# A ring of six modulation tiles in the first half, three of its slots lent by the ring of raw weights

## The chip, the cores and the metric

The kernel runs on the 8 cores of one Trainium2 chip. Every core runs the same program on its own 128 tokens (and on what these depend on) and reads all weights. The time is that of the slowest core, in microseconds (us).

## The reference

A trunk of two layers over 1024 tokens of width 1024, in float32. Each sub-layer is normed and modulated: shift, scale and gate are `silu(c)` times a large matrix, of which the kernel reads 14 x 1024 rows.

```
c_act = silu(c)
for l in range(2):
    sh1, sc1, g1, sh2, sc2, g2 = split(c_act @ ada_w[l] + ada_b[l], 6)
    h = rmsnorm(x) * (1 + sc1) + sh1
    # layer 0: gated linear recurrence; q, f, i, g = split(h @ w_in, 4), decay log_f from f, value i
    # layer 1: attention in a window of 128 tokens with sinks, over one k and v made after layer 0
    x = x + g1 * mixer(h)
    h = rmsnorm(x) * (1 + sc2) + sh2
    x = x + g2 * (square(relu(h @ mlp_w1[l])) @ mlp_w2[l])
return rmsnorm(x)
```

## The kernel before

**Two streams from memory.** SyncE's queue loads the weights in units of 128 x 1024 float32 (512 KB) in the order of their use: `f0`, `i0`, `f1`, `i1` (4 units each: gates and values of heads 0 to 3, then of 4 to 7), then `q`, `g`, `out` (8 each), and the rest. They go through seven slots of `raw`; unit u waits until the low part of unit u - 7 is made. GpSimd's queue loads the modulation matrix in 112 tiles of the same size. The first 16 come through SyncE. The others go through the three slots of `ada_raw`: tile t waits on `ada_done`, which counts the tiles that VectorE has read, until tile t - 3 is done.

**What each unit goes through.** ScalarE makes a high part `w_hi` (L506, `hi_upto`), VectorE the low part `w_lo` as the difference (L847, `lo_upto`). Both have five slots (`SPLIT`), freed by TensorE. TensorE multiplies high by high, low by high and high by low.

**What each modulation tile goes through.** One VectorE instruction multiplies the tile by `silu(c)` and sums the row (L854, `ada_tile`). `modulations(n)` takes the next n tiles at a fixed place of VectorE's order: `ADA_GATES` gives them for the gate stage of each half g, `(0, 3, 2)` and `(12, 8, 3)`: ahead of the first gate tile, after the fourth, after the eighth. `ADA_VALUES` gives them beside the eight value tiles, `(1, 3, 3, 3, 4, 4, 4, 3)`. These are the 78 tiles 16 to 93; 94 (`ADA_BEFORE`) and later come in the second projection of layer 0's MLP and at the queries of layer 1.

**The stage around the change**, for g = 0 and 1: eight gate tiles (TensorE); ScalarE takes |z|, exp, ln of them (L561, L563, L571); VectorE makes log f and the key's exponent (L951, L955) and sums over later tiles (`later`, L940); ScalarE makes the keys of the own tokens (L576) and the decayed keys (L583); then eight value tiles. In each group VectorE makes four low parts for the next group ahead of the eighth value tile, and four ahead of its fifth gate tile. TensorE's second gate group does six tiles ahead of its first sums over later tiles, which want the keys of L576. After the values come transposes of keys, then eight query tiles, each followed by sums over spans of tokens (`span_sums`), which want `spans` (loaded by SyncE at L443, converted by ScalarE at L651) and the split log gates (`lf_split`, L647 and L1039).

SyncE's queue is in order: masks ahead of unit 8, spans ahead of unit 21.

Of the kernel before, what the change touches and what calls it, by code (L numbers as in the profile page):

```python
# [19 lines left out]
T = 1024  # L20
# [5 lines left out]
OWN0 = T - OWN  # L26
# [16 lines left out]
UNIT = 1024  # L43
RAW, SPLIT = 7, 5
ADA_SLOTS = 3

EXTRA_GROUPS = (5, ADA_SLOTS, 1, 2, 1)
EXTRA = sum(EXTRA_GROUPS)
ADA_TILES = 14 * KT
ADA_FIRST = 2 * KT  # L50
# [2 lines left out]
    ((0, 3, 2), (12, 8, 3)), (1, 3, 3, 3, 4, 4, 4, 3), (0,) * KT, (3, 3, 2, 2, 2, 2, 0, 0), (2, 2))  # L53
ADA_BEFORE = ADA_TILES - sum(ADA_W2) - sum(ADA_Q1)
assert ADA_FIRST + sum(map(sum, ADA_GATES)) + 2 * sum(ADA_VALUES) + sum(ADA_QUERIES) == ADA_BEFORE
BATCH = 4
GATES_TOGETHER = TILES

# [13 lines left out]
PARTS = {}  # L72
# [8 lines left out]
ENDS = dict(f0=4, i0=4, f1=4, i1=4, q=1, g=1, out=1, w1=1, w2=4, kv=1, sq=4, so=8, m1=4, m2=32)  # L81

FIRST_EXTRA = N_UNITS - EXTRA


OWN_AT = dict(q=0, g=8, out=16, w1=24, w2=56, kv=64)
# [24 lines left out]
def build(nc, xT, weights, ada, cbc_in, cols, consts_in, spans_in, masks_in, fin_in, out):  # L111
# [3 lines left out]
    with ctx:  # L115
# [116 lines left out]
        bank = [banks2[i // 2][:, (i % 2) * BANK:(i % 2 + 1) * BANK] for i in range(8)]  # L232


        masks_in_sem, masks_set = sem("masks_in"), sem("masks_set")
        spans_in_sem, spans_done, rs_step, on_done = (sem(n) for n in ("spans_in", "spans_done", "rs_step", "on_done"))
        lfh_done, lfl_done = sem("lfh_done"), sem("lfl_done")
        c_in, cols_in, ones_set = sem("c_in"), sem("cols_in"), sem("ones_set")
        const_in, ada_in = sem("const_in"), [sem(f"ada_in{s}") for s in range(ADA_SLOTS)]
        first_in = [sem(f"first_in{k}") for k in range(KT)]  # L240
        first_mod, first_gain = sem("first_mod"), sem("first_gain")
        x_in = [sem(f"x_in{k}") for k in range(KT)]
# [15 lines left out]
        a_zero, sco_ready, sch_ready, mo_done, mh_done = (sem(n) for n in ("a_zero", "sco_ready", "sch_ready", "mo_done", "mh_done"))  # L258
        o_ready, o_done, osq_done, osum_ready, rs_done = (sem(n) for n in ("o_ready", "o_done", "osq_done", "osum_ready", "rs_done"))
        og_done, ohi_done, o_split = sem("og_done"), sem("ohi_done"), sem("o_split")  # L260
        xo_in, xs_done = sem("xo_in"), sem("xs_done")
        nsq_done, nsum_ready, nms_done, nrb_done = (sem(n) for n in ("nsq_done", "nsum_ready", "nms_done", "nrb_done"))
        nxn_done, nhi_done, nh_ready = (sem(n) for n in ("nxn_done", "nhi_done", "nh_ready"))
        r_done, rhi_done, hid_ready = sem("r_done"), sem("rhi_done"), sem("hid_ready")
# [9 lines left out]
        m_ready, mr_done, mq_done, mt_ready, mhi_done, mhid = (  # L274
            sem(n) for n in ("m_ready", "mr_done", "mq_done", "mt_ready", "mhi_done", "mhid"))
        fms_done = sem("fms_done")
        fin_in_sem, out_done = sem("fin_in"), sem("out_done")

        block = ctx.enter_context(nc.Block())

# [39 lines left out]
        def raw_place(u):  # L320

            if u >= FIRST_EXTRA:
                i, at = extra_group(u)
                return extra_places[i][:, at, :]
            return raw[:, u % RAW, :]

        def wait_raw(eng, u):

            if u >= FIRST_EXTRA:
                eng.wait_ge(extra_in[extra_group(u)[0]], 16)  # L330
            else:
                eng.wait_ge(raw_in[u % RAW], 16 * (u // RAW + 1))

        def wait(eng, s, v):

# [35 lines left out]
        def square_place(k):  # L371

            return (sq_all[:, 0, :], sq_all[:, 1, :], rb_all[:, :], hf_all[:, 1, :])[k % 4]

        def ada_place(a):

            if a < 8:
                return ada_h[:, a, :]
            return {11: ada_z[:, 0, :], 12: ada_z[:, 1, :], 13: ada_lo[:, :],
                    14: sq_all[:, 1, :], 15: ada_hi[:, :]}.get(a, ada_raw[:, a % ADA_SLOTS, :])  # L380

        def value_tile(n, gc):

# [14 lines left out]
        @block.sync  # L398
        def _(eng):

            def first_ada(a):
                eng.dma_start(ada_place(a), ada[a]).then_inc(first_in[a // 2], 16)

            def unit(u):

                wait(eng, lo_done, u - RAW + 1)
                eng.dma_start(raw_place(u), weights[u]).then_inc(raw_in[u % RAW], 16)

            def last_units():

                eng.wait_ge(pa_free, OWN_AT["kv"] + 4)
                eng.wait_ge(ada_done, ADA_TILES)
                u = FIRST_EXTRA
                for i, (place, n) in enumerate(zip(extra_places, EXTRA_GROUPS)):
                    if place in (raw_hq, raw_xq):
                        eng.wait_ge(q_ready, 2)
                    eng.dma_start(place[:, :, :], weights[u:u + n].rearrange("u p n -> p u n")).then_inc(extra_in[i], 16)
                    u += n

            for k in range(KT):  # L420
                eng.dma_start(x_all[:, k, :], xT[k]).then_inc(x_in[k], 16)  # L421
                if k == 5:
                    eng.dma_start(cact[:, 0, :], cbc_in).then_inc(c_in, 16)
            eng.dma_start(vecs[:, :], cols).then_inc(cols_in, 16)
            for a in range(ADA_FIRST):
                if a == 6:
                    eng.dma_start(consts[:, :], consts_in).then_inc(const_in, 16)
                if a == 14:
                    eng.wait_ge(sums_done, 1)
                if a in (2, 4, 8, 12):  # L430
                    unit((2, 4, 8, 12).index(a))
                first_ada(a)
            for u in range(4, FIRST_EXTRA):
                if u == PARTS["so"] + RAW:
                    last_units()
                if u == 8:

                    eng.wait_ge(h_ready, KT)
                    eng.dma_start(stage[:, :], masks_in).then_inc(masks_in_sem, 16)
                if u == PARTS["q"] + SPLIT:  # L440

                    wait(eng, kt_done, GROUPS * (TILES - 1))
                    eng.dma_start(spans_raw[:, :], spans_in).then_inc(spans_in_sem, 16)  # L443
                unit(u)
            wait(eng, f_step, 6)
            eng.dma_start(out, y1[:, :]).then_inc(out_done, 16)
            eng.wait_ge(out_done, 16)

        @block.gpsimd
        def _(eng):  # L450
# [4 lines left out]
            def own_start():  # L455

                eng.wait_ge(kt_done, GROUPS * (TILES - 1))
                eng.wait_ge(s_step, GROUPS * (TILES - 1))
                eng.memset(a_own[:, :, :], 0.0)
                eng.memset(a_halo[:, :, :], 0.0).then_inc(a_zero, 1)  # L460

                eng.wait_ge(o_done, GROUPS)
                eng.wait_ge(o_ready, GROUPS)
                eng.dma_start(x[:, :, :], xT[:, :, OWN0:T].rearrange("k p n -> p k n")).then_inc(xo_in, 16)


            for t in range(ADA_FIRST, ADA_TILES):
                eng.wait_ge(ada_done, max(11, t - ADA_SLOTS + 1))
                eng.dma_start(ada_place(t), ada[t]).then_inc(ada_in[t % ADA_SLOTS], 16)  # L469
                if t == ADA_FIRST + ADA_SLOTS - 1:  # L470
                    eng.wait_ge(masks_in_sem, 16)
                    eng.tensor_copy(masks[:, :], stage[:, :]).then_inc(masks_set, 1)
                if t == ADA_BEFORE + ADA_SLOTS - 1:
                    own_start()
# [1 line left out]
            wait(eng, pa_free, OWN_AT["kv"])  # L476
            eng.memset(pT1[HALO:P, :, :], 0.0)
            eng.memset(va[HALO:P, 1, :], 0.0).then_inc(a_zero, 1)
            eng.dma_start(fin[:, :], fin_in).then_inc(fin_in_sem, 16)

            eng.wait_ge(a_zero, 2)
            for a in range(4):
# [11 lines left out]
        def _(eng):  # L494
# [23 lines left out]

            for k in range(KT):
                if k == KT - 1:  # L520
                    eng.wait_ge(c_in, 16)
                    eng.activation(hf_all[:, 0, :], cact[:, 0, :], ACT.Sigmoid).then_inc(c_sig, 1)
                eng.wait_ge(x_in[k], 16)
                wait(eng, sq_sum if k % 2 else sq_used, k // 2 - 1)
                eng.activation(square_place(k), x_all[:, k, :], ACT.Square).then_inc(sq_done, 1)
# [23 lines left out]
            for g in range(GROUPS):  # L549
# [49 lines left out]
                gate_logs(1)  # L599
                for n in range(TILES):  # L600
                    if n == TILES - 1:
                        hi_upto(PARTS[f"i{g}"] + 3 + SPLIT)
                    vi = g * TILES + n
                    eng.wait_ge(v_ready, vi + 1)
                    if n == 0:
                        eng.wait_ge(masks_set, 1)
                    if 0 < n < TILES - 1:

                        wait(eng, s_step, g * (TILES - 1) + (n - 1 if n > 2 else 0))
                    eng.activation(value_tile(n, gc), value_bank(g, n), ACT.Copy).then_inc(v_done, 1)  # L610
                    if n in (1, 3):
                        decayed_keys(n + 3)
                        decayed_keys(n + 4)
# [33 lines left out]
                eng.activation(lf_split[hd % 2][:, 0, :, :], lf67[:, :, hd * P:(hd + 1) * P], ACT.Copy)\  # L647
                   .then_inc(lfh_done, 1)

            eng.wait_ge(spans_in_sem, 16)  # L650
            eng.activation(spans[:, :], spans_raw[:, :], ACT.Copy).then_inc(spans_done, 1)  # L651
            log_f_hi(0)
            log_f_hi(1)
# [185 lines left out]
        def _(eng):  # L839
# [31 lines left out]
            def modulations(n):  # L871

                for a in range(ada_at[0], min(ada_at[0] + n, ADA_TILES)):
                    eng.wait_ge(ada_in[a % ADA_SLOTS], 16 * ((a - ADA_FIRST) // ADA_SLOTS + 1))
                    ada_tile(a, a)
                    ada_at[0] = a + 1
                    if a % KT == KT - 1:
# [50 lines left out]
            for g in range(GROUPS):  # L928
# [35 lines left out]
                for n in range(TILES):  # L964
# [2 lines left out]
                        eng.wait_ge(s_step, g * (TILES - 1) + 1)  # L967
                        eng.tensor_copy(s_o[:, 4 * g:4 * g + 4, :], heads4(halo_bank(g), P)).then_inc(u_out, 1)
                    if n == TILES - 1:
                        lo_upto(u0 + 3 + SPLIT)  # L970
                    if n == 2:
                        sum_later(6)
                        sum_later(7)
# [140 lines left out]

            for d in range(KT):
                if d == 0:
                    eng.wait_ge(xo_in, 16)
                stream(OWN_AT["out"] + d, d, G1, 0)
                lo_upto(PARTS["out"] + d + SPLIT)
            rms(0)  # L1120
# [139 lines left out]
            lo_upto(N_UNITS - 1)  # L1260
            stream1(1)
            eng.wait_ge(fr_done, 2)
            eng.wait_ge(fin_in_sem, 16)
            eng.scalar_tensor_tensor(out=y1[:, :], in0=xt[:, :], scalar=stat[:, 5, 0:1], in1=fin[:, :],
                                     op0=ALU.mult, op1=ALU.mult).then_inc(f_step, 2)

# [528 lines left out]
```

## Time and profile before

| | |
|---|---|
| median of 3 runs | 798.85 us (798.32 to 799.55) |
| the profiled execution | 796.95 us |
| its span, slowest core (core 5) | 795.2 us |
| spans of cores 0 to 7 | 795.0, 779.6, 790.5, 791.4, 793.2, 795.2, 791.6, 791.6 us |
| busy on core 5 | TensorE 658.6, VectorE 575.1, ScalarE 404.6, GpSimd 68.7 us |

The profile is of one execution, and its rows are of core 5 unless they say otherwise; times in it count from the start of the span. Engines: PE is TensorE, DVE is VectorE, ACT is ScalarE, POOL is GpSimd, SP is SyncE. L847 is line 847 of the kernel; L1270 is a helper that all matmuls go through. PEclk is the clock granted to TensorE, as a share of full speed.

### The profile page before, as it was taken

To read this page: it belongs to the slowest core of one execution; us is meant where nothing else is said; L and a number is where in the kernel's file an instruction comes from. 1 tells how busy PE (TensorE), PEld (TensorE's weight loads), DVE (VectorE), ACT (ScalarE), POOL (GpSimd) and SP (SyncE) were. 2 spreads that over 40 slices of the span, in tenths; PEclk is the share of its full clock that TensorE was granted. 3 is DMA by queue.
4 is the path that set the end of the run, shared out by engine and by line. 5 is a ranking of instruction groups with operands and counts; after the bars stand their busy time and mean duration, and the time that the engine had idled before them with its cause. 6 is when DMAs were issued, how large, how long until landed. Compare 5 with 4: busy or idle time off the path is not lost.

```text
span 795.2 us, 9583 instructions; the slowest of 8 cores (779.6 to 795.2 us)
## 1 busy us (share of the span) xinstructions
PE 658.6 (83%) x3520; PEld 561.0 (71%) x3520; DVE 575.1 (72%) x914; ACT 404.6 (51%) x602; POOL 68.7 (9%) x116
## 2 busy tenths in 40 slices
PE   3299689969489985988888799999996848699995
PEld 1078457858267774987777799999996636488774
DVE  1896486464777457569657899988879585689885
ACT  4663771124252151861256566655446556678772
POOL 0001002211121122000000000001100121000000
PEclk9589899989799995999799899999997979799998
DMA  8995178777674878533013478789995687699930
GB/s 259 335 304 170 30 216 234 230 226 229 211 227 149 257 259 278 191 132 108 27 40 103 132 214 224 231 253 314 336 317 181 183 262 232 191 279 338 326 121 26
DMA packets 45486, 166.50 MB, mean 209 GB/s; under 512 B 4944, under 2 KB 5072, under 8 KB 45440
## 3 DMA queue, kind: packets, MB, share of 16 engines
q1 hardware_dynamic: 31280, 114.24, 45.9%
q0 software_dynamic: 14160, 51.65, 20.7%
q8 instruction: 28, 0.46, 0.3%
q14 instruction: 18, 0.15, 0.1%
HBM read 165.35 MB, written 0.52 MB: 209 GB/s over the span
## 4 chain that ended last, share of the span: by engine, by line
PE 28%; DMA 24%; DVE 22%; issue 20%; ACT 4%; SPq 1%; POOL 1%; DVEq 0%; ACTq 0%; POOLq 0%
PE bank L1270 27%; DMA ada_raw<-in_ada 20%; DVE ada_raw L854 6%; DVE w_lo L847 4%; DMA ada_h<-in_ada 2%; DVE e_b L991 2%; DMA raw<-in_weights 2%; ACT w_hi L506 1%; DVE bank L955 1%; POOL p_b L485 1%; DVE lf_ring L951 1%; DVE later L940 1%; DVE ada_h L854 1%; SPq L421 1%; DVE a_own L1025 1%
## 5 line engine op out<-in xcount | busy, mean ns | idle before, releaser
L847 DVE TENSOR_TENSOR w_lo<-raw,w_hi 128x1024 fp32r<-128x1024 f32 x176 | 211.4, 1220 | 31.5 <-ACT w_hi L506 30.8
L1270 PE MATMUL bank<-w_hi,h 128*128 128x512 f32 x640 | 206.7, 405 | 27.2 <-DVE h L395 13.7
L506 ACT ACTIVATE w_hi<-raw 128x1024 fp32r<-128x1024 f32 x176 | 184.5, 1056 | 53.6 <-DMA raw<-in_weights 34.0
L854 DVE CUSTOM_DVE_ANT_0 ada_raw<-ada_raw,cact 128x1024 f32<-128x1024 f32 x99 | 119.7, 1223 | 81.8 <-DMA ada_raw<-in_ada 81.4
L1270 PEld LDWEIGHTS bank<-w_hi,h 128*128 128x128 f32 x640 | 121.7, 193 | 58.0 <-issue 18.5
L1270 PE MATMUL bank<-w_lo,h 128*128 128x512 f32 x320 | 127.4, 398 | 0.0
L1270 PE MATMUL bank<-hl,w_hi 128*128 128x384 f32 x288 | 88.6, 377 | 9.2 <-DVE hl L1104 9.2
L469 POOL DMA_DIRECT2D ada_raw<-in_ada x96 | 51.7, 539 | 468.2 <-DVE ada_sum L854 465.1
L1270 PE MATMUL bank<-hl,w_lo 128*128 128x192 f32 x288 | 74.8, 260 | 0.0
L1270 PE MATMUL bank<-hid,w_hi 128*128 128x384 f32 x256 | 72.9, 359 | 0.0
L1270 PEld LDWEIGHTS bank<-w_lo,h 128*128 128x128 f32 x320 | 61.6, 192 | 13.9
L1270 PEld LDWEIGHTS bank<-hl,w_hi 128*128 128x128 f32 x288 | 56.3, 196 | 11.2 <-issue 9.8
L1270 PE MATMUL bank<-hid,w_lo 128*128 128x192 f32 x256 | 64.1, 250 | 0.0
L1270 PEld LDWEIGHTS bank<-hl,w_lo 128*128 128x128 f32 x288 | 57.8, 201 | 0.0
L621 ACT ACTIVATE t_b<-bank 128x192 f32<-128x192 f32 x68 | 22.3, 328 | 60.4 <-PE bank L1270 60.3
L1270 PEld LDWEIGHTS bank<-hid,w_lo 128*128 128x128 f32 x256 | 48.9, 191 | 0.0
L1270 PEld LDWEIGHTS bank<-hid,w_hi 128*128 128x128 f32 x256 | 48.0, 188 | 0.0
L1270 PE MATMUL bank<-h,w_hi 128*128 128x384 f32 x128 | 42.6, 394 | 6.2 <-ACT spans L651 3.2
L1270 PE MATMUL bank<-w_hi,hid 128*128 128x512 f32 x128 | 40.2, 395 | 2.9 <-DVE w_lo L847 2.9
L610 ACT ACTIVATE v_ring<-bank 128x512 f32<-128x512 f32 x12 | 7.2, 597 | 67.0 <-PE bank L1270 67.0
L1270 PE MATMUL bank<-h,w_lo 128*128 128x192 f32 x128 | 34.2, 267 | 0.0
L1270 PEld LDWEIGHTS bank<-h,w_hi 128*128 128x128 f32 x128 | 26.8, 210 | 7.4 <-DVE qg L979 3.7
(234 smaller groups left out, 978.1 us busy)
## 6 DMA issues: line engine op xcount, KB each, us to landing
raw<-in_weights SPq DMA_DIRECT2D x176, 512.0 KB, 7.8
ada_raw<-in_ada POOLq DMA_DIRECT2D x96, 512.0 KB, 5.4
x_all<-in_xT SPq DMA_DIRECT2D x8, 512.0 KB, 10.3
ada_h<-in_ada SPq DMA_DIRECT2D x8, 512.0 KB, 18.5
raw_h<-in_weights SPq DMA_DIRECT2D x1, 2560.0 KB, 12.8
ada_raw<-in_ada SPq DMA_DIRECT2D x3, 512.0 KB, 19.0
ada_raw<-in_weights SPq DMA_DIRECT2D x1, 1536.0 KB, 16.9
ada_z<-in_ada SPq DMA_DIRECT2D x2, 512.0 KB, 19.3
```

Source lines behind the costliest of these rows:

```text
L421: eng.dma_start(x_all[:, k, :], xT[k]).then_inc(x_in[k], 16)
L469: eng.dma_start(ada_place(t), ada[t]).then_inc(ada_in[t % ADA_SLOTS], 16)
L485: eng.tensor_tensor(p_b[:, m, :], p_b[:, m, :], stat[:, 7, m].rearrange("p (s o) -> p s o", o=1) .broadcast_to([P, 4, KEYS]), ALU.mult).th ...
L506: eng.activation(w_hi[:, v % SPLIT, :], raw_place(v), ACT.Copy).then_inc(hi_done, 1)
L621: eng.activation(t_b[:, i % 2, :], product_bank(i)[:, OWN:2 * OWN], ACT.Copy).then_inc(pa_t, 1)
L847: eng.tensor_tensor(w_lo[:, v % SPLIT, :], raw_place(v), w_hi[:, v % SPLIT, :].bitcast(f32), ALU.subtract).then_inc(lo_done, 1)
L854: eng.tensor_tensor_reduce(out=ada_place(a), in0=ada_place(a), in1=cact[:, 0, :], scale=1.0, scalar=0.0, op0=ALU.mult, op1=ALU.add, accum_ ...
L940: eng.tensor_tensor(later[:, n % 2, :], later[:, (n - 1) % 2, :], log_f(n - 1, gc), ALU.add).then_inc(later_done, 1)
L951: eng.scalar_tensor_tensor(out=f, in0=gate_bank(g, n), scalar=0.0, in1=f, op0=ALU.min, op1=ALU.subtract).then_inc(lf_done, 1)
L955: eng.tensor_tensor(gate_bank(g, n), gate_bank(g, n), f, ALU.subtract).then_inc(lnk_done, 1)
L991: ins = eng.tensor_tensor(spans4[:, :, :, side, :], spans4[:, :, :, side, :], src[:, :, :, side, :], ALU.mult)
L1270: return eng.matmul(o, a, b, start=start, stop=stop, skip_group_check=loose)
```

## The change

Up to the end of the value projections the raw weights use slots 0 to 3 alone, and slots 4 to 6 hold modulation tiles, so that their ring has six slots. From unit `PARTS["q"]` (16) the raw ring has seven slots again, counted anew, and from tile 94 the modulation ring has three. The first unit in each lent slot (units 20, 21, 22) waits until the last tile in it (91, 92, 93) has been read. In the second half, g = 1, the fourth part made ahead of the eighth value tile (unit 20) is left for the loop of the query tiles (`+ SPLIT - g`). The masks' conversion on GpSimd stands behind the issue of the sixth tile instead of the third. To have semaphores for the new slots, three loads of SyncE (c, masks, spans) share `tables_in`, and two of GpSimd (x, the final gain) share `x_fin_in`.

```diff
+LENT = 3
+RAW_EARLY = RAW - LENT
+def ada_slot(t):
+    return (t - ADA_FIRST) % (ADA_SLOTS + LENT) if t < ADA_BEFORE else (t - ADA_BEFORE) % ADA_SLOTS
+def ada_turn(t):
+    return sum(1 for a in range(ADA_FIRST, t + 1) if ada_slot(a) == ada_slot(t))
+def ada_before(t):
+    return max([a + 1 for a in range(ADA_FIRST, t) if ada_slot(a) == ada_slot(t)], default=0)
...
+def raw_slot(u):
+    return u % RAW_EARLY if u < PARTS["q"] else (u - PARTS["q"]) % RAW
+def raw_turn(u):
+    return sum(1 for v in range(u + 1) if raw_slot(v) == raw_slot(u))
+def raw_before(u):
+    return max([v + 1 for v in range(u) if raw_slot(v) == raw_slot(u)], default=0)
...
-            return raw[:, u % RAW, :]
+            return raw[:, raw_slot(u), :]
...
-                eng.wait_ge(raw_in[u % RAW], 16 * (u // RAW + 1))
+                eng.wait_ge(raw_in[raw_slot(u)], 16 * raw_turn(u))
...
+        def ada_ring(a):
+            s = a % ADA_SLOTS if a < ADA_FIRST else ada_slot(a)
+            return ada_raw[:, s, :] if s < ADA_SLOTS else raw[:, RAW_EARLY + s - ADA_SLOTS, :]
...
-                wait(eng, lo_done, u - RAW + 1)
-                eng.dma_start(raw_place(u), weights[u]).then_inc(raw_in[u % RAW], 16)
+                wait(eng, lo_done, raw_before(u))
+                if raw_before(u) == 0 and u >= PARTS["q"]:
+                    last = max(t for t in range(ADA_BEFORE) if ada_slot(t) == ADA_SLOTS + raw_slot(u) - RAW_EARLY)
+                    eng.wait_ge(ada_done, last + 1)
+                eng.dma_start(raw_place(u), weights[u]).then_inc(raw_in[raw_slot(u)], 16)
...
-                    eng.dma_start(spans_raw[:, :], spans_in).then_inc(spans_in_sem, 16)
+                    eng.dma_start(spans_raw[:, :], spans_in).then_inc(tables_in, 16)
...
-                eng.wait_ge(ada_done, max(11, t - ADA_SLOTS + 1))
-                eng.dma_start(ada_place(t), ada[t]).then_inc(ada_in[t % ADA_SLOTS], 16)
-                if t == ADA_FIRST + ADA_SLOTS - 1:
-                    eng.wait_ge(masks_in_sem, 16)
+                eng.wait_ge(ada_done, max(11, ada_before(t)))
+                eng.dma_start(ada_place(t), ada[t]).then_inc(ada_in[ada_slot(t)], 16)
+                if t == ADA_FIRST + ADA_SLOTS + LENT - 1:
+                    eng.wait_ge(tables_in, 32)
...
-                        hi_upto(PARTS[f"i{g}"] + 3 + SPLIT)
+                        hi_upto(PARTS[f"i{g}"] + 3 + SPLIT - g)
...
-            eng.wait_ge(spans_in_sem, 16)
+            eng.wait_ge(tables_in, 48)
...
-                    eng.wait_ge(ada_in[a % ADA_SLOTS], 16 * ((a - ADA_FIRST) // ADA_SLOTS + 1))
+                    eng.wait_ge(ada_in[ada_slot(a)], 16 * ada_turn(a))
...
-                        lo_upto(u0 + 3 + SPLIT)
+                        lo_upto(u0 + 3 + SPLIT - g)
```

## Rows read from the trace of the kernel before

**Rows 1.** The page, part 4: the chain that ended last, by line.

```profile
PE bank L1270 27%; DMA ada_raw<-in_ada 20%; DVE ada_raw L854 6%; DVE w_lo L847 4%; DMA ada_h<-in_ada 2%; DVE e_b L991 2%; DMA raw<-in_weights 2%; ACT w_hi L506 1%; DVE bank L955 1%; POOL p_b L485 1%; DVE lf_ring L951 1%; DVE later L940 1%; DVE ada_h L854 1%; SPq L421 1%; DVE a_own L1025 1%
```

**Rows 2.** Waits of VectorE, 85 to 345 us, core 5: total, times, longest.

```profile
DVE ada_raw L854 <- DMA ada_raw<-in_ada: 70.2, 41, 5.9
```

**Rows 3.** Waits of TensorE, same stretch and core.

```profile
PE bank L1270 <- ACT k L576: 17.8, 2, 11.4
PE bank L1270 <- DVE w_lo L847: 12.1, 4, 7.3
```

**Rows 4.** Timeline of TensorE: start us, us; in brackets the idle before.

```profile
117.06 1.02 PE L1270 MATMUL bank<-later,consts 128*128 128x512 f32 x2
...
170.37 1.22 PE L1270 MATMUL bank<-w_hi,h 128*128 128x512 f32 x2 [7.35 <-DVE w_lo L847]
...
214.73 1.19 PE L1270 MATMUL bank<-lf,consts 128*128 128x512 f32 x1 [11.44 <-ACT k L576]
...
235.18 0.73 PE L1270 MATMUL bank<-w_hi,h 128*128 128x512 f32 x2 [2.27 <-DVE w_lo L847]
...
296.96 0.66 PE L1270 MATMUL bank<-h,w_hi 128*128 128x384 f32 x1 [3.24 <-ACT spans L651]
...
311.38 1.19 PE L1270 MATMUL bank<-spans,lf_split 128*128 128x512 f32 x2 [9.86 <-DVE lf_split L1039]
```

**Rows 5.** Timeline of VectorE.

```profile
114.89 0.68 DVE L940 TENSOR_TENSOR later<-later,lf_ring 128x512 f32<-128x512 f32 x1
...
244.34 1.22 DVE L854 CUSTOM_DVE_ANT_0 ada_raw<-ada_raw,cact 128x1024 f32<-128x1024 f32 x1
...
307.02 1.22 DVE L854 CUSTOM_DVE_ANT_0 ada_raw<-ada_raw,cact 128x1024 f32<-128x1024 f32 x1
```

**Rows 6.** Timeline of ScalarE.

```profile
102.48 3.89 ACT L506 ACTIVATE w_hi<-raw 128x1024 fp32r<-128x1024 f32 x4
...
156.73 1.06 ACT L506 ACTIVATE w_hi<-raw 128x1024 fp32r<-128x1024 f32 x1 [1.75 <-PE bank L1270]
...
196.26 1.33 ACT L571 ACTIVATE lf_ring<-lf_ring,ones_m 128x512 f32<-128x512 f32 x2
...
291.18 1.06 ACT L506 ACTIVATE w_hi<-raw 128x1024 fp32r<-128x1024 f32 x1 [0.30 <-PE bank L1270]
...
295.26 1.45 ACT L651 ACTIVATE spans<-spans_raw 128x1472 fp32r<-128x1472 f32 x1
```

**Rows 7.** Line 469, GpSimd's issues: ns min/median/max; us to landing.

```profile
L469 POOL DMA_DIRECT2D ada_raw<-in_ada x96: 528/537/737, 62.3 to 630.4; - x96
...
DMA to landing us min/median/max: 3.6/5.4/12.5
```

**Rows 8.** Engines by stretch: busy us; last PEclk, DMA share, GB/s.

```profile
115.00:169.00 54.00, 48.02 (x230) 37.52 (x228) 32.04 (x55) 12.51 (x17) 12.38 (x23) 0.98 0.74 215
...
530.00:596.00 66.00, 66.00 (x464) 66.00 (x464) 53.82 (x74) 33.58 (x43) 7.42 (x14) 1.00 1.00 317
```

**Rows 9.** The same view right behind two waits of TensorE.

```profile
170.40:173.10 2.70, 2.70 (x7) 2.12 (x8) 2.70 (x3) 0.00 (x0) 0.00 (x0) 0.50 0.65 121
...
297.00:301.50 4.50, 4.50 (x16) 4.17 (x16) 2.92 (x8) 0.32 (x2) 1.08 (x2) 0.50 0.79 308
```

**Rows 10.** SyncE's loads to landing: weights at 101.7 to 108.2, and spans.

```profile
DMA to landing us min/median/max: 6.2/7.1/7.6
...
L443 SPq DMA_DIRECT2D spans_raw<-in_spans x1: 327/327/327, 266.3 to 266.3; - x1
...
DMA to landing us min/median/max: 6.6/6.6/6.6
```

**Rows 11.** Core 0: waits of TensorE, 85 to 345 us.

```profile
PE bank L1270 <- ACT k L576: 15.3, 2, 8.9
PE bank L1270 <- DVE lf_split L1039: 12.3, 1, 12.3
PE bank L1270 <- DVE w_lo L847: 9.0, 4, 6.2
```

More of the change, by code:

```diff
@@ L232, in build @@
         bank = [banks2[i // 2][:, (i % 2) * BANK:(i % 2 + 1) * BANK] for i in range(8)]
-        masks_in_sem, masks_set = sem("masks_in"), sem("masks_set")
-        spans_in_sem, spans_done, rs_step, on_done = (sem(n) for n in ("spans_in", "spans_done", "rs_step", "on_done"))
+        tables_in, masks_set = sem("tables_in"), sem("masks_set")
+        spans_done, rs_step, on_done = (sem(n) for n in ("spans_done", "rs_step", "on_done"))
         lfh_done, lfl_done = sem("lfh_done"), sem("lfl_done")
-        c_in, cols_in, ones_set = sem("c_in"), sem("cols_in"), sem("ones_set")
-        const_in, ada_in = sem("const_in"), [sem(f"ada_in{s}") for s in range(ADA_SLOTS)]
+        cols_in, ones_set = sem("cols_in"), sem("ones_set")
+        const_in, ada_in = sem("const_in"), [sem(f"ada_in{s}") for s in range(ADA_SLOTS + LENT)]
         first_in = [sem(f"first_in{k}") for k in range(KT)]
@@ L260, in build @@
         og_done, ohi_done, o_split = sem("og_done"), sem("ohi_done"), sem("o_split")
-        xo_in, xs_done = sem("xo_in"), sem("xs_done")
+        x_fin_in, xs_done = sem("x_fin_in"), sem("xs_done")
         nsq_done, nsum_ready, nms_done, nrb_done = (sem(n) for n in ("nsq_done", "nsum_ready", "nms_done", "nrb_done"))
@@ L276, in build @@
         fms_done = sem("fms_done")
-        fin_in_sem, out_done = sem("fin_in"), sem("out_done")
+        out_done = sem("out_done")
         block = ctx.enter_context(nc.Block())
@@ L379, in ada_place @@
             return {11: ada_z[:, 0, :], 12: ada_z[:, 1, :], 13: ada_lo[:, :],
-                    14: sq_all[:, 1, :], 15: ada_hi[:, :]}.get(a, ada_raw[:, a % ADA_SLOTS, :])
+                    14: sq_all[:, 1, :], 15: ada_hi[:, :]}.get(a, ada_ring(a))
         def value_tile(n, gc):
@@ L422, in _ @@
                 if k == 5:
-                    eng.dma_start(cact[:, 0, :], cbc_in).then_inc(c_in, 16)
+                    eng.dma_start(cact[:, 0, :], cbc_in).then_inc(tables_in, 16)
             eng.dma_start(vecs[:, :], cols).then_inc(cols_in, 16)
@@ L438, in _ @@
                     eng.wait_ge(h_ready, KT)
-                    eng.dma_start(stage[:, :], masks_in).then_inc(masks_in_sem, 16)
+                    eng.dma_start(stage[:, :], masks_in).then_inc(tables_in, 16)
                 if u == PARTS["q"] + SPLIT:
                     wait(eng, kt_done, GROUPS * (TILES - 1))
-                    eng.dma_start(spans_raw[:, :], spans_in).then_inc(spans_in_sem, 16)
+                    eng.dma_start(spans_raw[:, :], spans_in).then_inc(tables_in, 16)
                 unit(u)
@@ L463, in own_start @@
                 eng.wait_ge(o_ready, GROUPS)
-                eng.dma_start(x[:, :, :], xT[:, :, OWN0:T].rearrange("k p n -> p k n")).then_inc(xo_in, 16)
+                eng.dma_start(x[:, :, :], xT[:, :, OWN0:T].rearrange("k p n -> p k n")).then_inc(x_fin_in, 16)
             for t in range(ADA_FIRST, ADA_TILES):
-                eng.wait_ge(ada_done, max(11, t - ADA_SLOTS + 1))
-                eng.dma_start(ada_place(t), ada[t]).then_inc(ada_in[t % ADA_SLOTS], 16)
-                if t == ADA_FIRST + ADA_SLOTS - 1:
-                    eng.wait_ge(masks_in_sem, 16)
+                eng.wait_ge(ada_done, max(11, ada_before(t)))
+                eng.dma_start(ada_place(t), ada[t]).then_inc(ada_in[ada_slot(t)], 16)
+                if t == ADA_FIRST + ADA_SLOTS + LENT - 1:
+                    eng.wait_ge(tables_in, 32)
                     eng.tensor_copy(masks[:, :], stage[:, :]).then_inc(masks_set, 1)
@@ L478, in _ @@
             eng.memset(va[HALO:P, 1, :], 0.0).then_inc(a_zero, 1)
-            eng.dma_start(fin[:, :], fin_in).then_inc(fin_in_sem, 16)
+            eng.dma_start(fin[:, :], fin_in).then_inc(x_fin_in, 16)
             eng.wait_ge(a_zero, 2)
@@ L520, in _ @@
                 if k == KT - 1:
-                    eng.wait_ge(c_in, 16)
+                    eng.wait_ge(tables_in, 16)
                     eng.activation(hf_all[:, 0, :], cact[:, 0, :], ACT.Sigmoid).then_inc(c_sig, 1)
@@ L1116, in _ @@
                 if d == 0:
-                    eng.wait_ge(xo_in, 16)
+                    eng.wait_ge(x_fin_in, 16)
                 stream(OWN_AT["out"] + d, d, G1, 0)
@@ L1262, in _ @@
             eng.wait_ge(fr_done, 2)
-            eng.wait_ge(fin_in_sem, 16)
+            eng.wait_ge(x_fin_in, 32)
             eng.scalar_tensor_tensor(out=y1[:, :], in0=xt[:, :], scalar=stat[:, 5, 0:1], in1=fin[:, :],
```

## The prediction

> **What bounds the kernel now.** I read the page's chain of what ended last. After TensorE (27%), its largest share is the loading of modulation tiles, `ada_raw<-in_ada`, with 20% of the span [rows 1]. So the question was where somebody waits for VectorE's modulations. The waits between 85 and 345 us say it: VectorE sits 70.2 us in that stretch waiting for tiles [rows 2], and TensorE, which does not read these tiles, waits there for ScalarE's keys (17.8 us in two waits) and for the low parts of the weights (12.1 us in four) [rows 3]. The timeline of TensorE shows the places [rows 4]: 7.35 us at 170.4, 11.44 us at 214.7, 2.27 us at 235.2, 3.24 us at 297.0 and 9.86 us at 311.4.
>
> Three of them are VectorE arriving late from its modulations. The first low part is out at 170.3, one subtraction of 1.2 us after VectorE took it up [rows 4], though ScalarE had its high part by 157.8 (156.73 + 1.06) [rows 6]. The keys for which TensorE waits until 214.7 need the logs, which were there by 197.6 (196.26 + 1.33) [rows 6], two short instructions of VectorE (L951, L955) and one exponential: some 13 us of that are VectorE still at its twelve tiles. Its last three tiles begin at 307.0, and only behind them it splits the log gates (L1039), for which TensorE waits until 311.4 [rows 4, 5].
>
> Why VectorE is late: a tile costs it 1.22 us, and its next transfer starts only when the tile three before has been read [rows 5, 7]. A transfer needs 5.4 us at the median from issue to landing [rows 7], so three slots give at best a tile each 1.8 us, and the wait for the slot and the issue come on top. Over 115 to 169 us it is 24 tiles in 54 us, 2.25 us each. The DMA engines are busy 74% of that stretch at 215 GB/s, so fully busy they would move 290 GB/s; later in the kernel they do move 317 GB/s at a share of 1.00 [rows 8]. A tile of 524,288 bytes takes 1.81 us at 290 and 1.65 us at 317.
>
> **The change, part by part.**
>
> *Six slots.* Does VectorE then come in time? I go through the phases with the slower 1.81 us.
> First values: from 115.5 [rows 5], 24 tiles (2 + 22) lie ahead of the low parts. Six are there at the start, 18 x 1.81 = 32.6 plus 4 for the first landing gives 152. The high part comes at 157.8 [rows 6], so 5.8 us are to spare. The stall of 7.35 us goes.
> Second gates: when VectorE is through with the low parts (about 163), 15 tiles (3 + 12) lie ahead of the gate's first tile. Six are there. The other nine share the engines with four weight units whose loads start at 160: 13 x 1.81 = 23.5, plus 3 for the first landing, gives 186.5. With the 7.35 us and the clock (below) taken out, ScalarE's logs come at 197.6 - 8.8 = 188.8. Spare 2.3 us. TensorE itself reaches these sums at 203.3 - 8.8 = 194.5 and the keys can be there by about 192.6. The 11.44 us go.
> Then 8 tiles ahead of the low parts of the second values, six of them there: about 204. TensorE takes these values up at 232.9 today (235.18 - 2.27) and at 211.3 with the two long stalls and their clock out (7.35 + 11.44 + 2.8 = 21.6); the high part comes some 5 us ahead of that, as at 157.8 for 163.0 [rows 4, 6], and the subtraction must begin 1.2 us ahead. Needed between 206 and 210. The 2.27 us go.
> Second values: 25 tiles ahead of the low parts, the first at 244.3 today [rows 5] and at 220.4 with the 23.9 us of stalls and clock out. 19 x 1.81 = 34.4 plus 4 is 259. The high parts, the last of four at 291.2 [rows 6] and so the first 4.1 earlier, come at 263.2.
>
> *The clock.* After each of the two long stalls TensorE runs at a granted clock of 0.50 (1.2 of 2.4 GHz) for 2.7 us [rows 9]. The same work takes half of that at full clock: 1.4 us each, 2.8 together.
>
> *The raw ring of four.* Units 4 to 7 now follow the low parts 0 to 3, and are wanted only at 102 us and later; nothing is lost. Unit 8 is another matter. ScalarE converts units 5 to 8 in one go from 102.48 [rows 6], so it wants unit 8 at about 105.4. Its slot is that of unit 4, whose low part ends at 101.7: SyncE's next load is issued there, and loads from that place land in 7.1 us at the median (6.2 to 7.6) [rows 10]. So unit 8 comes at 108.8, 3.4 us late. Behind it in ScalarE's order stand the last gate tile's exponential, the logs of tiles 4 to 7 and the first value copies. Behind the logs VectorE makes the `later` sum of tile 5, and TensorE wants it at 117.1 [rows 4]; now it is ready at 115.5 [rows 5], then at 118.9. Price 1.8 us; bounds 0 (the unit lands in 4 us) and 4.
>
> *The spans behind the lent slots.* Unit 20 waits for tile 91 (ada_done 92), and in SyncE's order the load of the spans comes behind it. TensorE starts the query and gate tiles only with the spans converted. Today they are issued at 266.3, 29 us ahead of ScalarE's copy, and cost 3.24 us only because ScalarE reaches them late [rows 4, 6, 10]. New, told in today's clock of that place: ScalarE's fourth high part ran at 291.2 [rows 6]; it is now the third, from 289.8, that matters, since only three are left here. Its low part ends at 292.1, tile 91 at 293.3, then unit 20 and the spans. They land in 6.6 us today [rows 10] and ScalarE's copy takes 1.45 [rows 6]: about 301.6 against today's 296.9, 4.7 us lost. Bounds: the quickest tile landed in 3.6 us [rows 7], so at least 1.7 lost; with a landing of 10 us, 8 lost. The query tile ahead of the first span sums takes 4.5 us at clock 0.50 [rows 9], so these begin at 306.1 and not at 311.4: the 9.86 us shrink by 5.2 net. The work behind meets a warmer clock, for which I take 1.0 (0 to 2.5).
> ScalarE and VectorE convert unit 20 in the loop of the query tiles, together with 21; both wait there today, so nothing.
>
> *The merged semaphores* and the masks' place behind the sixth tile: the masks are converted at about 78 and wanted at 111; nothing.
>
> *A rule against it.* GpSimd's 96 issues take 528 to 737 ns, median 537 [rows 7], while VectorE works beside them. By the Trainium skill, SBUF — State Buffer, section "SBUF: two separate sides", a transfer issued from GpSimd can be starved of its descriptors while VectorE runs an instruction that holds the shared port pair, 620 ns becoming about 3100. By that page, as an estimate, a tile would come each 3.1 us, and slots would not help. By that rule the issues would show it; the trace does not agree.
>
> *Sum on core 5* (profiled execution 796.95 us, span 795.2): 7.35 + 11.44 + 2.27 + 5.2 + 2.8 + 1.0 - 1.8 = 28.3.
> *The other cores* waited less. Core 0, span 795.0, has 15.3 us for the keys (longest 8.9, the rest stays), 9.0 us for low parts (2.5 stay, as on core 5, where 12.1 - 7.35 - 2.27 = 2.5) and 12.3 for the log split [rows 11, 3]. It gains 8.9 + 6.5 + (12.3 - 4.7) + 2.8 + 1.0 - 1.8 = 25.0, and ends at 770.0 where core 5 ends at 766.9. The slowest core counts, so 25. I take off 0.5 for small waits left. Everything behind 311 us hangs on TensorE, and weight loads follow what VectorE frees, so the shift is kept to the end. 24.5 off the median of 798.85 gives 774.3; off the profiled execution, which is 1.9 below that median, it gives 772.5.
>
> **Rivals.**
> 1. *The transfers do not keep up* when eight cores draw harder in this stage. For it: single landings of 12.5 us [rows 7]. Against it: 317 GB/s later in the kernel [rows 8]. If a tile goes on costing 2.25 us, the phases end at 115.5 + 40.5 + 4 = 160, at 160 + 29.3 + 3 = 192.3 and at 220.4 + 42.8 + 4 = 267.2, so 2, 3 and 4 us late: of 24.5 some 15 are left, 784. At 2.6 us each it is 8, 8 and 11, and next to nothing is left in the first stalls, 795. I give 780 to 795.
> 2. *The spans land late*, 12 us or more after the issue, as weight loads do when the engines are full. 5.4 us more: 780.
> 3. *The six slots do nothing*, because what is issued by GpSimd goes no faster with six under way than with three (the page's rule above is one such mechanism). Then the costs stand alone. Tile 91 ends at 308.2 as now [rows 5], the spans come 8.2 us later at 316.4, and the query tile ends at 320.9 instead of 311.4: 9.5 + 1.8 = 11 slower, 810. It decides from the point where tile 91 comes less than 9.5 us earlier than today. Against it: with three under way a tile lands in 5.4 us and the engines still have a quarter of their time free [rows 7, 8]; that is a lack of requests, not of engines.
>
> **How the numbers follow.** Forecast 0.67 (own range 770 to 779), rival 1 0.14, rival 2 0.12, rival 3 0.05, rest 0.02. Predicted 774.3; range 769 to 786, which leaves out rival 3 and the worse half of rival 1. A measurement of this kernel tells a change of about 0.2% from none. All cases but rival 3 and the rest are faster: 0.94, same 0.01, slower 0.05.
>
> **What would show it.** VectorE's wait for tiles up to 311 us falls from 70 to about 30, with new waits for ScalarE's high parts and logs. TensorE: keys 17.8 to 6.4, low parts 12.1 to about 2.5, a wait for the spans grown from 3.2 to about 8, none for the log split, and a new one of 1 to 2 us near 118. ScalarE waits some 3 us for unit 8 near 105. GB/s in 115 to 169 rises from 215 to about 290 while tiles are wanted. Wrong would be: waits for keys that stay (the rate), or a query stage that starts over 10 us behind the last value tile (the spans).

## The result and the profile after

The changed kernel takes 773.93 us at the median, against 799.55 us for the kernel before in runs alternating with it: ratio 0.9685, 95% interval 0.9645 to 0.9724. The prediction was 774.3 us, range 769 to 786. The spread between executions is wider than before: 769.84 to 778.56 us. (Single executions of most of these kernels ran some per cent longer, with a lower granted clock on part of the cores; ratios, intervals and ranges of times leave them out, here and below, while medians do not.)

The profiled execution is the slowest of these, 778.56 us, its slowest core core 2 with 776.7 us. The spans of the eight cores are 758.3, 770.1, 776.7, 755.9, 759.2, 772.3, 758.4 and 768.8. Before, seven of the eight lay within 5 us.

The chain that ended last, by line; the loading of modulation tiles had 20% in it [rows 1]:

```profile
PE bank L1307 48%; DMA raw<-in_weights 6%; DMA ada_raw<-in_ada 4%; DVE w_lo L884 3%; DVE e_b L1028 2%; DVE ada_raw L891 1%; DMA spans_raw<-in_spans 1%; ACT w_hi L543 1%; POOL p_b L522 1%; DVE bank L992 1%; SPq L458 1%; DVE a_own L1062 1%; DVE xn L1145 0%; DVE lf_ring L988 0%; DVE hl L1141 0%
```

Waits of VectorE, 85 to 330 us, core 2 (total us, times, longest). The tiles now have two names, for the own and the lent slots, and together cost 12.3 us, where they cost 70.2 on core 5 before [rows 2]. VectorE now waits for ScalarE's high parts instead: it is through with its tiles ahead of them.

```profile
DVE w_lo L884 <- ACT w_hi L543: 26.6, 16, 6.5
...
DVE raw L891 <- DMA raw<-in_ada: 7.2, 14, 1.2
DVE ada_raw L891 <- DMA ada_raw<-in_ada: 5.1, 9, 1.1
```

Waits of TensorE in the same stretch:

```profile
PE bank L1307 <- ACT spans L688: 8.9, 1, 8.9
PE bank L1307 <- ACT k L613: 6.4, 1, 6.4
PE bank L1307 <- DVE w_lo L884: 2.5, 2, 1.5
PE bank L1307 <- DVE qg L1016: 2.3, 2, 1.8
PE bank L1307 <- DVE later L977: 1.7, 1, 1.7
PE bank L1307 <- DVE bank L992: 1.0, 1, 1.0
```

The keys cost 6.4 us and no longer 17.8, the low parts 2.5 and not 12.1 [rows 3]. (The waits for `qg` are not new: before, they came 18 us or more later, so that this window held few of them.) Of the five stalls in [rows 4] the three for late modulations and the one for the log split are gone on every core. The spans' grew from 3.2 to between 6.5 and 10.3 us, and two small ones are new: the later sum, 0.7 to 1.7 us on all eight cores, and the sum ahead of it (L992), 0.2 to 1.8 us on five of them. Between 122 us and the end of the value projections TensorE waits for nobody, on any core.

Here are the two new small ones in TensorE's timeline of core 5, and then what the granted clock does behind them, in the view by stretch of the same core (PEclk is the third figure from the end):

```profile
116.65 1.12 PE L1307 MATMUL bank<-lf_ring,consts 128*128 128x512 f32 x2 [1.26 <-DVE bank L992]
121.21 1.13 PE L1307 MATMUL bank<-later,consts 128*128 128x512 f32 x2 [1.72 <-DVE later L977]
```

```profile
122.00:135.00 13.00, 13.00 (x56) 10.66 (x56) 11.61 (x22) 1.29 (x2) 4.84 (x9) 0.74 0.79 218
```

Their cause is unit 8. ScalarE waits for it, here on core 2:

```profile
ACT w_hi L543 <- DMA raw<-in_weights: 4.5, 1, 4.5
```

And the rate on core 2, over the first stretch of [rows 8] and the one behind it (last two figures: share of the DMA engines, GB/s). By core it is 246 to 294 GB/s in the first and 271 to 292 in the second:

```profile
115.00:169.00 54.00, 51.27 (x235) 39.78 (x234) 41.32 (x68) 15.52 (x23) 12.92 (x24) 0.97 0.75 252
169.00:215.00 46.00, 46.00 (x196) 36.34 (x195) 36.92 (x64) 19.16 (x29) 12.37 (x23) 1.00 0.89 292
```

A tile now lands 7.5 us after its issue (median) and not 5.4 [rows 7]. That fits transfers that queue on the DMA engines, where before the engines waited for requests. GpSimd's issue itself still takes 537 ns:

```profile
L506 POOL DMA_DIRECT2D raw<-in_ada x39: 537/537/547, 58.4 to 260.4; - x39
...
DMA to landing us min/median/max: 4.1/7.5/12.5
```

### The profile page after: what moved, and what is told of

Read it like the earlier page. It is cut to its first block, busy times and chain, and to the rows that moved or that the text cites. A ratio compares the mean times of both kernels' runs of the same rounds, so it can differ in the third digit from the quotient of the medians.

```text
span 776.7 us, 9583 instructions; the slowest of 8 cores (755.9 to 776.7 us)
## 1 busy us (share of the span) xinstructions
PE 661.1 (85%) x3520; PEld 565.6 (73%) x3520; DVE 575.8 (74%) x914; ACT 405.7 (52%) x602; POOL 68.7 (9%) x116
## 4 chain that ended last, share of the span: by engine, by line
PE 49%; issue 19%; DVE 15%; DMA 10%; ACT 4%; POOL 1%; SPq 1%; ACTq 0%; DVEq 0%; POOLq 0%
PE bank L1307 48%; DMA raw<-in_weights 6%; DMA ada_raw<-in_ada 4%; DVE w_lo L884 3%; DVE e_b L1028 2%; DVE ada_raw L891 1%; DMA spans_raw<-in_spans 1%; ACT w_hi L543 1%; POOL p_b L522 1%; DVE bank L992 1%; SPq L458 1%; DVE a_own L1062 1%; DVE xn L1145 0%; DVE lf_ring L988 0%; DVE hl L1141 0%
## 5 line engine op out<-in xcount | busy, mean ns | idle before, releaser
L891 DVE CUSTOM_DVE_ANT_0 ada_raw<-ada_raw,cact 128x1024 f32<-128x1024 f32 x60 | 72.1, 1222 | 17.5 <-DMA ada_raw<-in_ada 16.8
L506 POOL DMA_DIRECT2D ada_raw<-in_ada x57 | 30.8, 540 | 349.4 <-DVE ada_sum L891 349.4
L891 DVE CUSTOM_DVE_ANT_0 raw<-raw,cact 128x1024 f32<-128x1024 f32 x39 | 46.6, 1222 | 7.4 <-DMA raw<-in_ada 7.2
L1307 PE MATMUL bank<-h,w_hi 128*128 128x384 f32 x128 | 40.8, 382 | 11.8 <-ACT spans L688 8.9
## 6 DMA issues: line engine op xcount, KB each, us to landing
ada_raw<-in_ada SPq DMA_DIRECT2D x3, 512.0 KB, 17.8
```

Of the source, the lines that this page charges most:

```text
L506: eng.dma_start(ada_place(t), ada[t]).then_inc(ada_in[ada_slot(t)], 16)
L891: eng.tensor_tensor_reduce(out=ada_place(a), in0=ada_place(a), in1=cact[:, 0, :], scale=1.0, scalar=0.0, op0=ALU.mult, op1=ALU.add, accum_ ...
L1307: return eng.matmul(o, a, b, start=start, stop=stop, skip_group_check=loose)
```

## Experiments

All were timed in five rounds against the kernel before, on the same chip as the others of their group; the ratio to it is the measure, as medians drift by some us from chip to chip.

**The changed kernel again**, beside the first group and beside the third.

> The changed kernel once more, beside the variants, so that they are compared on one chip. Theory: 774 us, ratio 0.968 to the kernel before, TensorE without a wait between 122 us and the last value tile on every core. The rival, that part of the gain was one lucky chip or run, expects a ratio nearer 1, above 0.975.

Measured 770.81 us, ratio 0.9697 (0.9668 to 0.9726). The gain stands, and no core has a wait between the later sum near 120 us and the spans.

> The changed kernel, on the same chip and beside the same runs of the kernel before as the next one. Expected ratio 0.969.

Measured 773.74 us, ratio 0.9671 (0.9642 to 0.9700).

**The costs alone.** The raw ring of four and the waits of units 20 to 22 stay, the modulation ring keeps three slots:

```diff
-    return (t - ADA_FIRST) % (ADA_SLOTS + LENT) if t < ADA_BEFORE else (t - ADA_BEFORE) % ADA_SLOTS
+    return (t - ADA_FIRST) % ADA_SLOTS
...
-                    last = max(t for t in range(ADA_BEFORE) if ada_slot(t) == ADA_SLOTS + raw_slot(u) - RAW_EARLY)
+                    last = ADA_BEFORE - LENT + raw_slot(u) - RAW_EARLY
...
-                if t == ADA_FIRST + ADA_SLOTS + LENT - 1:
+                if t == ADA_FIRST + ADA_SLOTS - 1:
```

> The raw ring keeps its four early slots, and units 20 to 22 keep their waits for tiles 91 to 93, but the modulation tiles stay in their three slots; the lent slots are empty. Theory (the gain is the deeper ring, the two costs stand beside it): all five stalls of before are back, unit 8 is late for 1.8 us, and the spans' load waits for tile 91: 9.5 + 1.8 = 11 us above the kernel before, 811 us. Rival (part of the gain came from loading fewer weights early, with less on the DMA engines): not slower than before, 795 to 800 us.

Measured 802.29 us against 795.86, ratio 1.0094 (1.0061 to 1.0127): slower by somewhat under 1%, so without the deeper ring the change loses. Waits of TensorE, 85 to 330 us, core 7:

```profile
PE bank L1307 <- ACT spans L688: 19.6, 1, 19.6
PE bank L1307 <- ACT k L613: 15.9, 2, 9.5
PE bank L1307 <- DVE w_lo L884: 9.6, 4, 6.1
PE bank L1307 <- DVE later L977: 1.7, 1, 1.7
PE bank L1307 <- DVE bank L992: 1.6, 1, 1.6
```

The stalls of before are back and the spans have taken the log split's place. The loss is 7.5 us (0.94% of 799), not the 11 of the theory. On core 5 SyncE issues the spans at 302.2, so tile 91 ended near 302 and not at 308.2 as before. In 244 to 302 us that core loads 25 tiles and one weight unit, where the kernel before loads 24 tiles, three units and the spans. That fewer other transfers are what brings the tiles sooner is read from these counts; no run varied them alone.

**Both costs away, the lent slots left empty**, to see whether anything else of the layout counts: the edit above with the two that follow.

> The run with the costs alone, with both of them taken away as well: a raw ring of four whose three lent slots stay empty, three modulation slots, the spans ahead of unit 20 and unit 8 later. Theory (the deeper ring is the whole gain, the two costs the whole price): as the kernel before, 0.995 to 1.000. It may be a little faster, since units 13 to 22 are loaded later and leave the DMA engines to the tiles: tile 91 came about 6 us earlier in the run with the costs alone. Rival (a raw ring of four has a price of its own, or loading fewer weights early is itself a gain): above 1.005 or below 0.99.

Measured 796.77 us against 799.35, ratio 0.9972 (0.9948 to 0.9996). So the smaller raw ring costs nothing by itself, and neither do the shared semaphores. All of the gain needs the deeper ring: the same ring filled (both costs away, 764.11 us, below) is 32.7 us faster on the same chip.

**The spans first.** Their load stands one place earlier in SyncE's queue, ahead of unit 20.

```diff
-                if u == PARTS["q"] + SPLIT:
+                if u == PARTS["q"] + SPLIT - 1:
```

> The changed kernel with the spans' load one place earlier in SyncE's queue, ahead of unit 20 and so ahead of its wait for tile 91. Theory: TensorE's wait for the spans falls to the 3.2 us of before, 3.3 to 7 us less than in the changed kernel by core, and the rest stays: 769 us. Rival (the wait only moves on, to unit 20 or to the split log gates): TensorE waits as long a little later, 773 to 775.

Measured 764.38 us, ratio 0.9604 (0.9581 to 0.9628), 7.4 us (0.93%) below the changed kernel beside it, where the theory had 5. The wait for the spans is 3.24 us on all eight cores, and none takes its place. The rival is out.

**Unit 8 later.** In the first half its two parts are made with the next four, not in the gate stage.

```diff
-                hi_upto(PARTS[f"f{g}"] + 3 + SPLIT)
+                hi_upto(PARTS[f"f{g}"] + 2 + SPLIT + g)
...
-                        lo_upto(PARTS[f"f{g}"] + 3 + SPLIT)
+                        lo_upto(PARTS[f"f{g}"] + 2 + SPLIT + g)
```

> The changed kernel, with unit 8 left out of the parts made in the first gate stage (high part and low part alike) and made with the next four ahead of the eighth value tile. Theory: the waits of TensorE near 117 us (0.2 to 1.8 us for L992, 1.2 to 1.7 for the later sum) go, and with them the clock of 0.50 into which two of the eight cores fell behind them (0.74 and 0.87 over 122 to 135 us); the spans' wait stays. The typical core gains 2 to 3 us, the slowest 3 to 6: ratio 0.963 to 0.966 to the kernel before, against 0.9697 of the changed kernel. Rival (the slowest core is made by something else, the spans' landing of 4.8 or 7.5 us): 1 us or less, ratio 0.968.

Measured 765.80 us, ratio 0.9634 (0.9600 to 0.9668). The changed kernel was not timed on this chip. Its ratios on the others are 0.9685, 0.9697 and 0.9671, so that the gain is 3 to 5 us, with intervals that touch or overlap. The traces show the cause: the waits for L992 and the later sum are gone on all eight cores, and the granted clock over 122 to 135 us is 1.00 on all eight. All waits of TensorE over 1 us, 85 to 300 us, core 5:

```profile
PE bank L1307 <- ACT spans L688: 8.6, 1, 8.6
PE bank L1307 <- ACT k L613: 6.4, 1, 6.4
PE bank L1307 <- DVE w_lo L884: 2.5, 1, 2.5
```

**Both together**, in two groups.

> Both costs taken away: the spans ahead of unit 20, and unit 8 later. Theory (the two costs are separate and add up): 0.9604 less some 3 us, ratio 0.956 to 0.958, 761 us, and no wait of TensorE between 107 us and the spans' 3.2 us. Rival (with one gone the other lies hidden): ratio as with the spans alone, 0.960.

Measured 762.24 us, ratio 0.9585 (0.9542 to 0.9628). Interval and size leave it open here whether this is better than the spans alone.

> Both costs taken away, on the same chip as the run ahead of it. Theory: 0.9585, 9 us below the changed kernel. Rival (part of that difference lay in the chip): less than 5 us below it.

Measured 764.11 us, ratio 0.9548 (0.9520 to 0.9577), against 0.9671 of the changed kernel beside it: 9.6 us less. That is somewhat less than the 7.4 and the 3 to 5 us of the single edits added up, and the gap is no larger than the noise between chips. This is the fastest kernel of the study. Waits of TensorE from 85 to 300 us, core 3 of the first group; all eight cores show these three:

```profile
PE bank L1307 <- ACT k L613: 6.4, 1, 6.4
PE bank L1307 <- ACT spans L688: 3.2, 1, 3.2
PE bank L1307 <- DVE w_lo L884: 2.5, 1, 2.5
```

**How deep must the ring be?** First two slots lent and not three (`LENT = 2`).

> Two slots lent and not three: a modulation ring of five, a raw ring of five up to the value projections' end. Unit 8 then waits for the low part of unit 3 and not of unit 4, and unit 20 does not wait for a modulation tile, so the spans are loaded early. Theory (five slots already let the DMA engines run full, since 5 x 524,288 bytes in 5.4 us are 485 GB/s against the 317 they move): no stall comes back, the wait for the later sum near 118 us goes, the wait for the spans falls from 6.5 to 10 us to 3.2: 5 to 8 us below the changed kernel, 767 us. Rival (VectorE needs the sixth tile in store): the wait for low parts or keys comes back with 1 to 3 us per place, and the time stays at 772 to 776.

Measured 768.64 us, ratio 0.9664 (0.9640 to 0.9687), some 3 us below the changed kernel beside it (0.9697) and not 5 to 8. I had one thing wrong: the wait near 118 us went, but one like it came back 107 us later, 1.7 to 3.3 us on all eight cores. With five slots and the numbering begun anew at unit 16, unit 16 falls into the slot of unit 15, whose low part is made just ahead of it. TensorE, core 3:

```profile
225.69 1.12 PE L1307 MATMUL bank<-lf_ring,consts 128*128 128x512 f32 x2 [2.32 <-DVE bank L992]
```

So the depth was tested once more with that repaired and the spans first:

```diff
-LENT = 3
+LENT = 2
...
-    return u % RAW_EARLY if u < PARTS["q"] else (u - PARTS["q"]) % RAW
+    return u % RAW_EARLY if u < PARTS["q"] - 1 else (u - PARTS["q"] + 1) % RAW
```

> Two slots lent, the raw ring renumbered from unit 15 so that no unit falls into the slot of the one just ahead, and the spans ahead of unit 20: a ring of five without either cost, the like of the run with both costs taken away but for one slot. Theory (five slots at 7.5 us each give 1.5 us a tile, less than the 1.65 to 1.8 of the DMA engines, so the sixth slot brings nothing): the same time as that run within 2 us, 761 us, ratio 0.957. Rival (the sixth slot carries VectorE over late landings): waits for low parts or keys come back on some cores, 765 to 768 us.

Measured 761.34 to 769.63 us, ratio 0.9617 (0.9565 to 0.9668); the interval holds the ratio of the ring of six without costs on the same chip (0.9585). The waits tell more: from 85 to 300 us all eight cores have the same three as above and no other. The mean of the eight cores' spans in the profiled executions is 757.1 us, and 756.4 with six slots. Five slots carry what six do, as far as stalls and this mean show it; whether the sixth is worth a few us on the slowest core is open.

**One slot lent** (`LENT = 1`).

> One slot lent: a modulation ring of four, a raw ring of six. Unit 8, unit 16 and the spans are all on time, so this is depth four without either cost. Theory (a slot is held for the transfer's 5 us and some 2.5 us of waits, issue and reading, so three slots gave 2.25 us a tile and four give 1.9): the first stall all but goes, the keys' stall keeps 2 to 4 us, the spans' wait stays 3.2 and the split log gates about 2: 774 us, ratio 0.972. Rival (four slots already fill the DMA engines): no stall left, 765 us, ratio 0.961. Rival (six are needed): half the gain, 785 us.

Measured 764.29 to 766.50 us, ratio 0.9624 (0.9574 to 0.9673). Waits of TensorE from 85 to 300 us, core 6:

```profile
PE bank L1307 <- ACT k L613: 7.1, 2, 6.4
PE bank L1307 <- DVE w_lo L884: 5.4, 3, 2.9
PE bank L1307 <- ACT spans L688: 3.2, 1, 3.2
```

Four of the eight cores keep a second stall for keys (0.4 to 2.3 us), and beside it a late low part or log split (0.3 to 2.9 us); four have none. A ring of four stands at the edge. It gives already at least as much as the change did, since it comes without its two costs: the mean span of its cores is 757.3 us, within 1 us of five and six slots. I had expected somewhat more stall and a ratio of 0.972; between the theory and the first rival (0.961) the result lies nearer the rival.

## Why the prediction was right, and which steps missed

*Six slots.* The phases came out as worked: of the stalls for late low parts, keys and the log split none is left on any core, and what stays (6.4 and 2.5 us) is what the prediction left standing. The check on the rate is the empty ring (0.997) against the full one without costs (0.955 to 0.959): 30 to 34 us hang on the depth, which the prediction had put at 7.35 + 11.44 + 2.27 + 9.86 + 2.8 = 33.7 for core 5. The rate itself was guessed at 290 GB/s over 115 to 169 us and was 246 to 294 by core: short of the guess on all but one core, and still enough.

*The spans.* Predicted: from 3.2 to about 8 us; measured 6.5 to 10.3 by core. The landing, taken as 6.6, falls into two groups, 4.8 to 5.4 and 6.8 to 8.6 us, and the wait goes with it. Taking it away brought 7.4 us, the upper end of the wait's growth and a little more; the mean growth in the changed kernel beside it was 4.7 us.

*Unit 8, the term that was mis-sized.* The step "Price 1.8 us" has the place and the cause right: ScalarE waits, and the later sum costs 1.72 us on most cores. But it looked at one thing TensorE wants from behind the logs. The sum ahead of it (L992) waits too, 0.2 to 1.8 us on five cores. And it took no account of the clock. Where the two waits came to 2.7 and 3.0 us, on cores 2 and 5, the granted clock fell to 0.50 for a while, 0.87 and 0.74 over the next 13 us. That is up to 0.26 x 13 = 3.4 us, so 6.4 us on core 5 in place of 1.8 and beyond the upper bound of 4. (Core 7, with 3.5 us of waits, kept its clock.) Making unit 8 later brought 3 to 5 us.

*The slowest core.* The prediction had core 0 last at 770.0 and core 5 at 766.9. Core 0 ended at 758.3, core 5 at 772.3 and core 2 at 776.7. The gains per core were worked out as if each kept its place. In the three profiled executions of the changed kernel the four cores on which the spans land late are also the four slowest, and which four they are changes. But neither the wait for the spans nor the clock behind unit 8 is large enough for the differences at the end. Core 2 ended 18.4 us behind core 0; when ScalarE began to copy the spans, it was 6.1 behind (282.8 against 276.7). Most of the rest came far later, where the change touches nothing. One such stretch, the same work in layer 1's attention (ScalarE's L805 to L818), on core 2 and then on core 0:

```profile
604.00:639.30 35.30, 21.11 (x113) 16.76 (x112) 23.82 (x48) 16.97 (x39) 10.06 (x7) 0.66 0.81 284
593.30:623.00 29.70, 18.02 (x109) 13.86 (x107) 23.86 (x48) 17.06 (x40) 9.53 (x7) 0.83 0.86 286
```

The granted clock was 0.66 and 0.83, and core 2 took 5.6 us longer. Before the change this stretch took 29.8 to 32.6 us by core. What makes it longer on one core is open. That the total came out within 0.4 us is luck: the typical core is faster than forecast (the median of the eight spans is 764), and the slowest core loses that again, in part to the clock behind unit 8 and in part to what stays open here.

*Rival 3*, that the costs stand alone, was priced at 11 us and is 7.5. The step "Tile 91 ends at 308.2 as now" failed: it ended 6 us sooner.

*VectorE's wait for tiles* was to fall to 30 us and fell to 12 to 17 by core. The 1.0 us for a warmer clock behind the spans can be read from the span sums of core 5: they take 26.9 us from first to last and not 29.0, so that it was 2.1 and lay within the 0 to 2.5.

*The rule of the Trainium skill* (SBUF — State Buffer, section "SBUF: two separate sides"), that VectorE can starve GpSimd's transfers of descriptors while it holds the ports that both share: nothing of it shows here. The issue of a tile takes 537 ns at the median with VectorE busier than before, and six under way move up to 294 GB/s.

## What to carry to other kernels

Count the depth of a ring by the time that one slot is taken, not by the transfer alone. Here three slots gave a tile each 2.25 us, so one was taken for about 6.8; the parts read one by one (landing 5.4, issue 0.54, reading 1.22) come to 7.2. (The 7.5 us that two of the expectations take would have given 2.5 us a tile with three slots.) By this estimate four slots give 1.7 to 1.8 us a tile, just at the 1.65 to 1.81 of the DMA engines, and the runs put four at the edge and five beyond it. When slots are lent from another ring, look for the one element that now follows the one just ahead of it, and for what stands behind a new wait in an in-order queue; here both costs went when one load and one conversion were moved, for 9.6 us. A small wait of TensorE must be priced with the clock that it may cost.

## What the runs showed of the hardware

- Two waits of TensorE of 1.26 and 1.72 us, 2.8 us of work apart, stood ahead of a granted clock of 0.50 on core 5 (0.74 over 13 us). On core 6 a pair of 0.73 and 1.72, and on core 7 even one of 1.8 and 1.7, left it at 1.00. So the size of the waits alone does not decide; what does, stays open.
- With six transfers under way a 512 KB tile lands in 7.5 us and not 5.4, while the rate over 169 to 215 us on core 2 rises from 234 to 292 GB/s at a share of 0.89.
- The spans' load of 736 KB, behind one weight unit and with no modulation tile beside it, landed after 4.8 to 5.4 us on half of the cores and 6.8 to 8.6 on the others, in the same execution. The halves follow a pattern: of the cores 0 and 1, 2 and 3, 4 and 5, 6 and 7 one lands early and the other late, and the early one is each time the one that issued the load sooner by its own span (271.2 and 273.1 us on cores 0 and 1). This holds for all sixteen pairs in the four profiles that load the spans behind unit 20 with six slots in use. It looks as if the cores of a pair shared something on the way, but no run tests it.
